# A hybrid decoder step: the sampled compressed branch with one query per partition, and a silu four row chunks later

## The diff under test

The scores are turned round: one matmul with the queries as weights puts a query on each of 64 partitions and the segments along them. The maximum is one reduction, the exponential of ScalarE takes it as bias and sums as it goes, VectorE normalises, and two TensorE transposes put the weights back with segments on partitions, where the importance (pr) and the product with the values (cpv) read them. The output copy (co) no longer multiplies. The join of values (A1) stands before the copy of the turned weights (pb), and the output copy of the last selected round (e3, `taken(b, '3')`) behind it. The silu for values (`silu(e, act, dve, 1)`) moves in ScalarE's queue from before the copies of row chunks 0 and 1 to behind those of chunks 2 and 3. The first selected score waits for C1 in place of the removed step cs0.

```diff
                 if k == 0:
                     e.wait_ge(dve_s, dve.at[f"bi.{b}"])
-                    e.wait_ge(dve_s, dve.at[f"cs0.{b}"])
+                    e.wait_ge(dve_s, dve.at[f"C1.{b}"])
...
                     if a:
                         act.wait(e, f"x2.{b}")
-                    for k in range(2):
-                        mm = nc.tensor.matmul(bk(SCORES['c'], 8)[:, k, :], KC[:, k * P:(k + 1) * P], QBD[:, 0, q, :], start=True, stop=(k == 0))
-                        if k:
-                            mm = nc.tensor.matmul(bk(SCORES['c'], 8)[:, k, :], cb('identb'), cb('padmask'), start=False, stop=True)
-                    pe.done(e, f"c4.{q}", mm)
+                    pe.done(e, f"c4.{q}", nc.tensor.matmul(bk(SCORES['c'])[0:COLS, 0:NSEG], QBD[:, 0, q, :], KC[:, :], start=True, stop=True))
                 if a:
                     turn(b, '3')
                 if c:
-                    cq.halves(e, pe, act, 1, (5, 6))
-                    dve.wait(e, f"cx0.{q}")
-                    pe.done(e, f"cmt.{q}", nc.tensor.transpose(bk(C_AT)[0:COLS, 0:P], MX[:, :], ident))
-                if c:
-                    cq.halves(e, pe, act, 1, (6, 8))
-                    dve.wait(e, f"cnd.{q}")
-                    pe.done(e, f"cnb.{q}", nc.tensor.matmul(bk(C_AT)[:, P:P + COLS], v['ones'][0:COLS, :], nd[:, :], start=True, stop=True))
+                    cq.halves(e, pe, act, 1, (5, 8))
                 if a:
                     values(b, '3')
                 if c:
-                    dve.wait(e, f"cps.{q}")
-                    pe.done(e, f"csb.{q}", nc.tensor.matmul(bk(C_AT)[:, 192:256], v['ones'][:, :], sm[:, 1, :], start=True, stop=True))
+                    dve.wait(e, f"pn.{q}")
+                    for k in range(2):
+                        mm = nc.tensor.transpose(bk(C_AT, 8)[:, k, :], PQ[:, k * P:(k + 1) * P], ident[0:COLS, 0:COLS])
+                    pe.done(e, f"pt.{q}", mm)
...
                 if a:
                     kt(b, 0)
-                    cb_.silu(e, act, dve, 1)
                 X(0)
                 for j in range(8):
                     if a and j < 7:
                         kt(b, j + 1)
                     if j < 7:
                         X(2 * j + 2)
+                    if a and j == 0:
+                        cb_.silu(e, act, dve, 1)
...
                 if c:
-                    dve.wait(e, f"cs0.{q}")
-                    act.done(e, f"ce.{q}", nc.scalar.activation(PB[:, :, :], PB[:, :, :], ACT.Exp, scale=SCALE))
+                    dve.wait(e, f"cnx.{q}")
+                    act.done(e, f"ce.{q}", nc.scalar.activation(PQ[:, 0:NSEG - 1], bk(SCORES['c'])[0:COLS, 0:NSEG - 1], ACT.Exp, scale=SCALE,
+                                                                bias=cn[:, 1:2], accum_out=cn[:, 2:3]))
                     cq.half_copy(e, act, pe, dve, 1)
...
                     pe.wait(e, f"c4.{q}")
-                    dve.link(e, f"cx0.{q}", nc.vector.tensor_reduce(MX[:, :], C.rearrange("p n c -> p c n"), AX.X, ALU.max))
-                    pe.wait(e, f"cmt.{q}")
-                    dve.link(e, f"cm.{q}", nc.vector.tensor_reduce(m1[:, :], bk(C_AT)[0:COLS, 0:P], AX.X, ALU.max))
-                    dve.link(e, f"cnd.{q}", nc.vector.tensor_scalar(nd[:, :], ident[0:COLS, 0:COLS], m1[:, :], -1.0, ALU.mult, ALU.mult))
-                    pe.wait(e, f"cnb.{q}")
-                    dve.link(e, f"cnm.{q}", nc.vector.tensor_copy(sm[:, 0, :], bk(C_AT)[:, P:P + COLS]))
-                    dve.done(e, f"cs0.{q}", nc.vector.tensor_tensor(PB[:, :, :], C, b_(sm[:, 0, :], 1, [P, 2, COLS]), ALU.add))
+                    dve.link(e, f"cx0.{q}", nc.vector.tensor_reduce(cn[:, 0:1], bk(SCORES['c'])[0:COLS, 0:NSEG - 1], AX.X, ALU.max))
+                    dve.done(e, f"cnx.{q}", nc.vector.tensor_scalar(cn[:, 1:2], cn[:, 0:1], -SCALE, None, ALU.mult))
                     act.wait(e, f"ce.{q}")
-                    dve.link(e, f"cps.{q}", nc.vector.tensor_reduce(sm[:, 1, :], PB[:, :, :].rearrange("p n c -> p c n"), AX.X, ALU.add))
+                    dve.link(e, f"ccl.{q}", nc.vector.tensor_scalar(cn[:, 3:4], cn[:, 2:3], 1e-30, None, ALU.max))
+                    dve.link(e, f"crc.{q}", nc.vector.reciprocal(cn[:, 3:4], cn[:, 3:4]))
+                    dve.done(e, f"pn.{q}", nc.vector.tensor_tensor(PQ[:, 0:NSEG - 1], PQ[:, 0:NSEG - 1], cn[:, 3:4].broadcast_to([COLS, NSEG - 1]), ALU.mult))
+                    cq.join(e, dve, act, pe, 1)
+                    pe.wait(e, f"pt.{q}")
+                    dve.link(e, f"pb.{q}", nc.vector.tensor_copy(PB[:, :, :], bk(C_AT, 8)[:, 0:2, :]))
+                    for k in range(2):
+                        dve.done(e, f"pr{k}.{q}", nc.vector.tensor_reduce(PR[:, k, :].rearrange("p (g t) -> p g t", g=G),
+                                                                          PB[:, k, :].rearrange("p (g r t) -> p g t r", g=G, r=R), AX.X, ALU.add))
                 if a:
                     taken(b, '3')
-                if c:
-                    pe.wait(e, f"csb.{q}")
...
-                    cq.join(e, dve, act, pe, 1)
                 if not a:
                     Rr(0, 4, q + 1)
```

More of the change, by code:

```diff
@@ L1602, in sample_attention @@
     RP = sb(scope, "RP", [P, 4, 2 * G, PAIRS, HD])
[L1603 to L1607, removed]
+    PQ = sb(scope, "PQ", [COLS, 2 * P])
+    cn = sb(scope, "cn", [COLS, 4])
+    PR = sb(scope, "PR", [P, 2, 16])
     top = sb(scope, "top", [16, 3, NBLK + 1])
@@ L1648, in sample_attention @@
     names_pe, names_act = ["q0", "q1", "k"], []
-    names_dve = [f"R{i}.0" for i in range(4)] + ["z0", "z1", "z2", "z4", "z3"] + [f"q{i}{g}" for i in range(2) for g in range(G)] + ["k"]
+    names_dve = [f"R{i}.0" for i in range(4)] + ["z0", "z1", "z2", "z4", "z5", "z3"] + [f"q{i}{g}" for i in range(2) for g in range(G)] + ["k"]
     for p in range(-1, NB):
@@ L1660, in sample_attention @@
                          6: at("vw S2 v0"), 7: at("t1")}[j]
-        names_pe += at("S3 v1 t2") + (["t0"] if not c else []) + co("H0") + at("v2") + co("C0 c4") + at("t3") + co("cmt H1 cnb") + at("v3") + \
-            co("csb")
-        names_act += at("kt0 HS1") + co("X0 X1")
+        names_pe += at("S3 v1 t2") + (["t0"] if not c else []) + co("H0") + at("v2") + co("C0 c4") + at("t3") + co("H1") + at("v3") + co("pt")
+        names_act += at("kt0") + co("X0 X1")
         for j in range(8):
             names_act += (at(f"kt{j+1}") + co(f"X{2*j+2} X{2*j+3}") if j < 7 else [])
-            names_act += {1: at("wt"), 2: pr("we"), 3: at("xw"), 4: at("x0 cw"), 5: at("c0 x1"), 6: at("x2"), 7: at("c1")}.get(j, [])
+            names_act += {0: at("HS1"), 1: at("wt"), 2: pr("we"), 3: at("xw"), 4: at("x0 cw"), 5: at("c0 x1"), 6: at("x2"), 7: at("c1")}.get(j, [])
         names_act += at("c2 x3") + co("HT0 HS0") + at("c3") + co("ce HT1")
@@ L1669, in sample_attention @@
             at("mn mw nw") + co("R10 R11") + pr("wl ls ow os") + at("m0 n0") + pr("ot0 ot1 lt") + co("R12 R13") + at("m1 n1") + co("R14 R15") + \
-            at("ew m2 n2 e0 m3 n3 e1") + co("A0") + at("e2") + co("C0") + (nx("R0 R1 R2 R3") if a else []) + co("cx0 cm cnd cnm cs0 cps") + at("e3") + \
-            co("ccl crc pn pr0 pr1 A1") + (nx("R0 R1 R2 R3") if not a else [])
+            at("ew m2 n2 e0 m3 n3 e1") + co("A0") + at("e2") + co("C0") + (nx("R0 R1 R2 R3") if a else []) + co("cx0 cnx ccl crc pn A1 pb pr0 pr1") + at("e3") + \
+            (nx("R0 R1 R2 R3") if not a else [])
     names_pe += [f"mt.{last}", f"mb.{last}", f"cb.{last}", "t1", "t2", "tl"]
@@ L1877, in _ @@
                         for k in range(2):
-                            mm = nc.tensor.matmul(bk(C_AT)[0:16, 320:320 + NBLK], PR[:, 1, k, 0:16], cf('overlap', NBLK)[:, k, :], start=(k == 0), stop=(k == 1))
+                            mm = nc.tensor.matmul(bk(C_AT)[0:16, 320:320 + NBLK], PR[:, k, :], cf('overlap', NBLK)[:, k, :], start=(k == 0), stop=(k == 1))
                         pe.done(e, f"sc.{b}", mm)
@@ L2105, in _ @@
                 cb_, cq = cps[max(b, 0)], cps[min(q, last)]
-                C = bk(SCORES['c'], 8)[:, 0:2, :]
                 def Rr(lo, hi, q):
@@ L2119, in _ @@
                     dve.done(e, "z4", nc.vector.memset(BM[:, :], 0.0))
+                    dve.done(e, "z5", nc.vector.memset(PQ[:, :], 0.0))
                     dve.link(e, "z3", nc.vector.memset(HS[:, :, :], 0.0))
@@ L2152, in _ @@
                         o = g * HD
-                        dve.done(e, f"co{g}.{b}", nc.vector.tensor_tensor(OT[o:o + HD, 0, :, b, :],
-                                                                          bk(C_AT)[o:o + HD, 256 + g * 32:256 + (g + 1) * 32].rearrange("p (r t) -> p r t", r=R),
-                                                                          sm[o:o + HD, 3, g * 32:(g + 1) * 32].rearrange("p (r t) -> p r t", r=R), ALU.mult))
+                        dve.done(e, f"co{g}.{b}", nc.vector.tensor_copy(OT[o:o + HD, 0, :, b, :],
```

(1 more changed line is left out.)

## The program it belongs to

```python
def _compress(rows, w1, b1, w2):
    ...
    for i in range(r):
        h = h + jnp.einsum('bnsgd,sde->bnge', seg[:, i:i + n_cmp], w1[i * CMP_STRIDE:(i + 1) * CMP_STRIDE])
    return jnp.einsum('bnge,ef->bngf', jax.nn.silu(h), w2)

def _nsa_compressed(q, qpos, k_c, v_c):
    ...
    s = jnp.einsum('btgrd,bngd->btgrn', qg, k_c).astype(jnp.float32) * (HEAD_DIM ** -0.5)
    ...
    p = _masked_softmax(s, mask)
    o = jnp.einsum('btgrn,bngd->btgrd', p.astype(v_c.dtype), v_c).reshape(B, T, H, D)
    return o, jnp.sum(p, axis=3)
```

## The kernel as it stood

| | |
|---|---|
| median of 3 runs | 2347.95 us (2346.02 to 2353.54) |
| the profiled execution: its time, its span | 2353.77 us, 2352.5 us |
| TensorE matmul busy (PE) | 2021.6 us, 86% of the span |
| TensorE weight load busy (PEld) | 1392.0 us, 59% |
| VectorE busy (DVE) | 1044.9 us, 44% |
| ScalarE busy (ACT) | 844.9 us, 36% |
| HBM read and written | 106 GB/s over the span |

### Its profile

One profiled execution on the slowest core, in us unless ns is written; L12 is line 12 of the kernel. 1 busy time (PEld: TensorE's weight loads), 2 busy tenths in 40 slices (PEclk: granted clock), 3 DMA queues, 4 the chain that ended last, 5 costly groups with the idle time before them and its releaser, 6 DMA issues. The chain is left out here.

```text
span 2352.5 us, 35237 instructions
## 1 busy us (share of the span) xinstructions
PE 2021.6 (86%) x11656; PEld 1392.0 (59%) x11656; DVE 1044.9 (44%) x2704; ACT 844.9 (36%) x1918; POOL 492.0 (21%) x776
## 2 busy tenths in 40 slices
PE   6999957988868999996969998688888699999967
PEld 3644446778756666664336444567777476666643
DVE  2164265467533454443122543655665344444422
ACT  2211103334335665551222112133344356555502
POOL 0110001223243433420001100012232443444100
PEclk9999966889979999997989999678999799999989
DMA  5453010000058867953044521100000777788331
GB/s 184 152 173 106 27 42 23 1 1 10 1 132 194 197 180 177 200 144 111 11 156 154 197 72 39 29 15 1 10 1 7 174 194 175 184 199 195 95 121 40
DMA packets 173052, 242.57 MB, mean 103 GB/s; under 512 B 50714, under 2 KB 132282, under 8 KB 172192
## 3 DMA queue, kind: packets, MB, share of 16 engines
q1 hardware_dynamic: 143328, 146.81, 23.3%
q0 software_dynamic: 29536, 93.43, 14.4%
HBM read 223.23 MB, written 25.50 MB: 106 GB/s over the span
## 5 line engine op out<-in xcount | busy, mean ns | idle before, releaser
L609 PE MATMUL bank<-W,hT 128*128 128x512 f32 (+3 forms) x1152 | 447.4, 539 | 13.6 <-DMA W<-in_w_in 9.3
L609 PEld LDWEIGHTS bank<-W,hT 128*128 128x128 f32 x1152 | 216.5, 194 | 202.7 <-issue 172.5
L978 PE MATMUL bank<-XT,W 128*128 128x256 f32 (+1 forms) x768 | 248.7, 459 | 0.0
L1035 POOL DMA_DIRECT2D PS<-in_cache_nsa_kv x256 | 150.6, 588 | 268.4 <-issue 221.2
L1264 ACT ACTIVATE Pr<-bank,mx 128x31 f32<-128x31 f32 (+4 forms) x192 | 85.6, 446 | 305.1 <-DVE mx L1459 295.7
L1035 POOL DMA_DIRECT2D SHARED<-in_cache_nsa_kv x256 | 151.1, 591 | 198.2 <-DVE RP L948 87.5
L1231 POOL TENSOR_TENSOR work<-UP,SHARED 128x512 f32<-128x512 f32 x56 | 73.3, 1312 | 545.0 <-DVE UP L1531 425.0
L960 PE MATMUL bank<-CF,RP 128*128 128x128 f32 x1024 | 148.3, 293 | 38.3 <-ACT XT L967 24.5
L978 PEld LDWEIGHTS bank<-XT,W 128*128 128x128 f32 x768 | 134.7, 190 | 64.3 <-issue 47.0
L967 ACT ACTIVATE XT<-bank 128x512 f32<-128x512 f32 x256 | 140.2, 597 | 56.6 <-PE bank L960 56.1
L960 PEld LDWEIGHTS bank<-CF,RP 128*128 128x128 f32 x1024 | 126.9, 152 | 46.0 <-DVE RP L948 43.3
(11 more groups left out here) (435 smaller groups left out, 3563.3 us busy)
## 6 DMA issues: line engine op xcount, KB each, us to landing
SHARED<-in_cache_nsa_kv SPq DMA_DIRECT2D x256, 128.0 KB, 4.6
SHARED<-in_cache_nsa_kv POOLq DMA_DIRECT2D x256, 128.0 KB, 4.2
PS<-in_cache_nsa_kv POOLq DMA_DIRECT2D x256, 128.0 KB, 4.5
PS<-in_cache_nsa_kv SPq DMA_DIRECT2D x256, 128.0 KB, 4.9
W<-in_w_in SPq DMA_DIRECT2D x48, 512.0 KB, 3.7
XS<-scratch_conv_p POOLq DMA_DIRECT2D x24, 384.0 KB, 4.5
PW<-in_state_nsa_win SPq DMA_DIRECT2D x16, 512.0 KB, 3.8
Wo<-in_w_out SPq DMA_DIRECT2D x4, 2048.0 KB, 12.1
```

Of the source, the lines that this page charges most:

```text
L609: return nc.tensor.matmul(bk((c * NTILE + t) % BANKS)[:, 0:b - a], hT[:, k, t * P:(t + 1) * P], W[:, k // 2, k % 2, 0:b - a], start=(k == ...
L978: mm = nc_(self.v).tensor.matmul(out, self.v['W1'][:, kv, s, :], seg[:, s], start=(s == 0), stop=(s == SEG // PAIRS - 1))
L1035: e.dma_start(where[side * HD:(side + 1) * HD, slot, :, :], A['cache_nsa_kv'][l, page].rearrange("(p r) a g d -> p r (a g d)", r=PAIRS)[:, ...
```

## Timing with the edit

The kernel now needs 0.79% less time.

The changed kernel takes 2329.21 us (median of 6 runs, 2320.44 to 2335.54) against 2348.18 us before (6 runs, 2340.40 to 2353.54). The ratio is 0.9921, with a 95% interval of 0.9900 to 0.9942: 19 us faster.

What follows compares the result with a forecast made beforehand. TensorE, ending last, was taken as the bound: 1.95 + 0.35 + 1.2 + 0.5 - 1.4 = 2.6 us per handover, times 16 about 42 us, less a fifth for late rows: 34 us, 2314 us, range 2292 to 2338.

Steps and rivals of the forecast that it cites:

- this wait and its way out: Handover between sequences: TensorE idles 1.95 us because row copies stand behind ScalarE's silu; moving copies of chunks 0 to 3 out.
- the remaining wait: Values' second matmul at the handover still waits for table load and silu: 1.4 us of TensorE idling left.
- the 0.35 us wait for the column sum: Compressed softmax at the handover: the column sum costs TensorE another 0.35 us, counted as gained.
- 0.5 us of TensorE work: Softmax per partition: transposed maximum, its spread and column sums dropped, two back transposes added; 0.5 us saved per handover.
- that start: Silu for values at the handover: placed behind the value branch's join, which ends at 2024.95; silu's time given as 2025.81.
- The step that failed: Granted clock 0.88 in the stretch with idle time, 0.69 in the next: about 1.2 us lost, counted at each handover.
- Rows that arrive too late: DMA share 1.08 in both stretches read; a fifth taken off the gain of about 42 us, leaving 34 us.
- 16 handovers as alike: Sixteen periods, eight sequences in each layer: 2.6 us per handover times 16, about 42 us.
- The strongest way named to the other side: Saturated DMA paces periods; exponential, normalisation and back transposes form a longer serial wait: 0.7 us more per period, 2359 us; slower 0.06.

## Afterwards

### Why the prediction was right in direction and place, and 15 us too high in its gain

**The main cause of the gain is the silu's place in ScalarE's queue.** With that move alone the kernel took 2336.1 us against 2349.3 (0.9939, 0.9914 to 0.9965), by the medians about three quarters of what the whole change brings (0.9921, 0.9900 to 0.9942). Before, the copies of the first row chunks stood behind a table load and silu, and TensorE idled 1.95 us at each handover from one sequence to the next. These are TensorE and ScalarE at one handover in the trace of before: the transposes of the first chunks ended at 2024.02, and their copies began 1.7 us later.

```profile
2022.98 1.04 PE L960 MATMUL bank<-CF,RP 128*128 128x128 f32 x8
...
2025.71 1.05 ACT L967 ACTIVATE XT<-bank 128x512 f32<-128x512 f32 x2
```

With the move TensorE goes on with transposes and waits 0.94 us for the silu later. The difference, 1.01 us, is what the period between two softmaxes lost (46.84 to 45.82 us at full clock). The forecast named this wait and its way out; it put the remaining wait at 1.4 us, 0.5 us too long.

**The softmax with a query per partition is worth 0.59 us of a full-clock period, and the times don't show it clear of noise.** The forecast gave it 0.85 us: the 0.35 us wait for the column sum, which did go, and 0.5 us of TensorE work, for which 0.24 us are left (0.59 - 0.35). With this part alone the kernel took 2352.6 us against 2349.3 (1.0009, 0.9990 to 1.0027), and the intervals of the move with it (0.9900 to 0.9942) and without it (0.9914 to 0.9965) overlap. In the trace of this part alone TensorE idles the same 1.95 us at a handover, though the values' join comes earlier. ScalarE's table load, which stands behind its first key copy, sets the start of the silu in both kernels; the forecast had put that start down to the join. And the granted clock fell there in 10 of 12 periods, where it had fallen in 6 of 12 before, which took 6.3 of the 7.1 us that the shorter periods gained. The clock over whole runs agrees: 0.907 in the median of its 12 runs, 0.912 in the 22 of the kernel before.

**The step that failed is the clock.** The forecast read 0.69 of the full granted clock in one stretch of one handover and took 1.2 us back at all 16 handovers, 19 us in all. A fall did cost that and more (a period took 48.4 instead of 46.8 us), but the trace of before had it in only 6 of the 12 periods that are left without the first of each layer, and the changed kernel still has it in 5 of 12. Between these two traces one fall in 12 went, 1.6 / 12 = 0.13 us per handover instead of 1.2. A second handover read from the trace of before, with the same idle time and a granted clock of 1.00, would have shown this. With the measured terms the sum is 1.95 + 0.35 + 0.13 + 0.24 - 0.94 = 1.7 us per handover instead of 2.6.

The Trainium skill, "TensorE: Matmul & The Clock Gate", section "HAM oscillation — how this bites in real kernels", tells of a kernel whose clock falls at every wait for a transfer between two groups of matmuls, so that the next group starts slow. The longest waits here agree: in the first period of each layer TensorE waits 4.5 to 6.7 us for rows, and the granted clock over that period is 0.90 to 0.94 in all five kernels. At the shorter waits behind it the fall need not come each time: with 1.95 us of idling it came at 6 of 12 handovers in one kernel and at 10 of 12 in another, with 0.94 us at 5 of 12 in two kernels, and with two waits of 0.19 and 0.26 us at none. What decides at which handovers it falls was not settled.

**Rows that arrive too late cost less than forecast, and elsewhere.** The forecast took off a fifth, 8 us, since the DMA was saturated. At the later handovers no row copy of the changed kernel holds TensorE up. The loss is in the first period of each layer, which got 2.2 and 1.0 us longer (50.5 to 52.8, and 50.9 to 51.9 us). Here are TensorE and VectorE at that handover of the first layer, before the change and then after it:

```profile
718.51 0.89 DVE L948 COPY RP<-SHARED 128x512 f32<-128x512 f32 x2 [2.14 <-DMA SHARED<-in_cache_nsa_kv]
718.99 1.97 PE L960 MATMUL bank<-CF,RP 128*128 128x128 f32 x8 [4.48 <-DVE RP L948]
```

```profile
714.05 0.43 DVE L948 COPY RP<-SHARED 128x512 f32<-128x512 f32 x1 [5.05 <-DMA SHARED<-in_cache_nsa_kv]
714.53 1.97 PE L960 MATMUL bank<-CF,RP 128*128 128x128 f32 x8 [6.69 <-DVE RP L948]
```

TensorE idles 6.69 us there (4.48 before) while VectorE waits 5.05 us for cache rows (2.14 before). The rewritten softmax brings a layer's first softmax forward, from 32.6 to 31.1 us behind the stage's first transpose of queries. But the row transposes behind it start at 38.7 us in the first layer and 37.2 us in the second, where they had started at 38.0 and 38.6: the rows set that start, once later and once earlier, and why they came when they did was not settled. Behind this wait the values' second matmul now waits another 0.98 and 0.82 us for the silu, which had run while TensorE waited for rows.

**The sum.** The forecast took 16 handovers as alike. The first of each layer waits for rows, and behind the last sequence of a layer no row chunks follow, which leaves 12. So the measured terms make 12 x 1.72 = 20.7 us, less 3.3 us for the two first periods: 17.4 us. The traces show 17.5 us: the way from a layer's first compressed softmax to its last went from 336.4 to 329.1 us and from 336.8 to 326.6 us. With 3.0 us ahead of the first softmax and 1.0 us behind the last that is the 21.5 us of the stage; the medians differ by 19 us. One trace of each kernel does not tell how many clock falls another run has, and the changed kernel's six runs spread over 15 us, with granted clocks of 0.909 to 0.915. That the forecast was no further off is in part luck: the remaining wait put 0.5 us too long and the 8 us taken off for late rows, of which 3.3 came, made up for part of the clock's 1.2 us.

The strongest way named to the other side, a saturated DMA pacing the periods with a longer serial softmax in front of the next sequence, did not come: no later handover waits for rows, and the join of the values ends 0.4 us behind the start of the turning back of the weights, where it ended 2.7 us behind that of the column sum.

### What to carry to other kernels

Before a move in an in-order queue, ask what stands behind the moved instruction: here a 2.0 us table load and silu held up row copies whose transposes had ended 1.7 us before, and by the measured times one changed place paid more than a rewritten softmax. Read a periodic cost at several periods before multiplying it; one handover showed the slow clock, the next one didn't. When a gain seems to be nil, compare periods of the same clock: the rewritten softmax alone did shorten them, and clock falls took it back.

### What the runs showed of the hardware

- Cutting TensorE's idling at a handover from 0.94 to 0.45 us, by moving one group of matmuls behind two others, left all 12 later periods of the trace at 44.84 us with the granted clock at 1.00, where the changed kernel has falls in 5 of 12. That is worth 0.41 us in each period and another 1.6 us in those where the clock had fallen. The kernel took 2319.3 us against 2349.3 (0.9862).
- The fall changes between the two levels, 2.4 and 1.2 GHz: eight row transposes take 1.04 us at one and 1.90 us in the fallen stretch. Over 4 us the mean there is 0.58, and inside the fall it is 0.50:

```profile
2005.00:2007.00 2.00, 2.00 (x12) 2.00 (x10) 0.16 (x1) 1.49 (x3) 1.13 (x3) 0.50 1.09 230
```

- The Trainium skill, "ScalarE: Activation LUTs", section "What ACT_TABLE_LOAD costs", gives 1283 ns for a table load and about 1380 ns more for a drain. The load agrees (1.28 us); the second part does not show here. In the changed kernel the load starts at 2000.12 and the silu at 2001.41, and the row copies before it had ended at 2000.10 (1998.98 + 1.12).
